# Index scores moved between the key and value products, with the query projection behind them

## The diff under test

The index keys (64 columns) and the index weights (8) share one weight unit, where each had its own before and the keys lay in it twice. The second copy of the keys is now made by a transfer on the chip. After the index queries the key products start, with one index score behind each of the eight; two, or one, follow each value product. The eight query units come after that, and the first attention score stands before the last of them. Rounds of the pick are spread over value products and query units. Four relu buffers stand where there were two.

```diff
-          ("dsa_c", 4), ("dsa_qidx", 4), ("dsa_q", 8), ("uk", 2), ("uv", 2), ("dsa_out", 8),
+          ("dsa_c", 3), ("dsa_qidx", 4), ("uk", 2), ("uv", 2), ("dsa_q", 8), ("dsa_out", 8),
...
+INDEX_WITH_VALUES = [[8], [9], [10, 11], [12], [13], [14, 15]]
-        relu_s = get("relu_s", [P, 2, T])
+        relu_s = get("relu_s", [P, 4, T])
... (ScalarE)
+            act.wait_ge(s_("kidx_ready"), 1)
+            act.dma_start(kidx[IDX_DIM:2 * IDX_DIM, :], kidx[0:IDX_DIM, :]).then_inc(s_("kidx_doubled"), 16)
... (TensorE)
+            pe.wait_ge(s_("clo_ready"), 2)
+            for i in range(8):
+                k, j = i // 4, i % 4
...
+                if k == 0:
+                    pe.wait_ge(acc_free, MT["dsa_qidx"] + j + 1)
+                else:
+                    pe.wait_ge(s_("kh_copied"), j + 1)
+                for c in range(2):
...
+                    nc.tensor.matmul(acc[j][:, 0:T], wh, c_hi[:, c, :], start=(c == 0), stop=False)
+                    nc.tensor.matmul(acc[j][:, 0:T], wh, c_lo[:, c, :], start=False, stop=False)
+                    ins = nc.tensor.matmul(acc[j][:, 0:T], wl, c_hi[:, c, :], start=False, stop=(c == 1))
...
+                index_scores(i)
+            for g in range(6):
... (value products as before)
+                for t in INDEX_WITH_VALUES[g]:
+                    index_scores(t)
...
+            for m in range(ATT_HEADS):
+                project_query(m)
+                if m == ATT_HEADS - 2:
+                    scores1(0)
             for t in range(2 * ATT_HEADS + 2):
+                if t == 1:
+                    pe.wait_ge(acc_free, MT["dsa_q"] + ATT_HEADS)
                 if t + 1 < 2 * ATT_HEADS:
                     scores1(t + 1)
                 if 1 <= t <= 2 * ATT_HEADS:
                     transpose1(t - 1)
... (VectorE)
+            take_top(0, [4, 5])
+            for m in range(ATT_HEADS - 1):
+                project_query(m)
+                if m == 0:
+                    take_top(0, [6, 7])
+                elif m < 5:
+                    take_top(1, [2 * m - 2, 2 * m - 1])
...
+                if t == 0:
+                    project_query(ATT_HEADS - 1)
```

More of the change, by code:

```diff
@@ L68 @@
 MT_OF = [("k", 4), ("v", 8), ("q", 4), ("r", 8), ("gla_out", 8), ("ffn0_in", 44), ("ffn0_out", 8),
-         ("dsa_c", 4), ("dsa_qidx", 4), ("dsa_q", 8), ("uk", 8), ("uv", 6), ("dsa_out", 8),
+         ("dsa_c", 3), ("dsa_qidx", 4), ("dsa_q", 8), ("dsa_out", 8),
          ("ffn1_in", 44), ("ffn1_out", 8), ("lru_rec", 8), ("lru_mix", 8), ("lru_out", 8),
@@ L214, in build @@
         kidx = get("kidx", [P, T])
-        widx_T = get("widx_T", [IDX_HEADS, SEQ])
+        widx_T = get("widx_T", [P, SEQ])
         widx = get("widx", [P, 2, IDX_HEADS])
@@ L615, in _ @@
             root("mix1", allt)
-            for k in range(1, 4):
+            for k in range(1, 3):
                 ahead("dsa_c", k)
@@ L628, in _, with index_relu @@
                 nc.scalar.copy(c_hi[:, n, :], c_T[:, n, :]).then_inc(s_("chi_ready"), 1)
+            def index_relu(t):
+                act.wait_ge(s_("idx_psum"), t + 1)
+                if t >= 4:
+                    act.wait_ge(s_("idx_added"), t - 3)
+                n = T if t // IDX_HEADS else T - P
+                nc.scalar.activation(relu_s[:, t % 4, 0:n], pa[t % 2][:, 0:n], ACT.Relu, scale=IDX_DIM ** -0.5)\
+                    .then_inc(s_("relu_ready"), 1)
+            for i in range(8):
+                if i % 4 == 0:
+                    ahead("uk", i // 4)
+                if i % 4 < 3:
+                    act.wait_ge(s_("kh_psum"), 3 * (i // 4) + i % 4 + 1)
+                else:
+                    act.wait_ge(units_used, FIRST["uk"] + i // 4 + 1)
+                nc.scalar.copy(kh[:, i, :], acc[i % 4][:, 0:T]).then_inc(s_("kh_copied"), 1)
+                index_relu(i)
@@ new lines, in _ @@
+            for g in range(6):
+                k, b = g // 3, g % 3
+                if b == 0:
+                    ahead("uv", k)
+                n = min(P, T - b * P)
+                if b < 2:
+                    act.wait_ge(s_("vh_psum"), 2 * k + b + 1)
+                else:
+                    act.wait_ge(units_used, FIRST["uv"] + k + 1)
+                nc.scalar.copy(vh[0:n, b, k * 512:(k + 1) * 512], acc[g % 4][0:n, :]).then_inc(s_("vh_copied"), 1)
+                for t in INDEX_WITH_VALUES[g]:
+                    index_relu(t)
@@ L630, in _ @@
             for m in range(ATT_HEADS):
                 ahead("dsa_q", m)
[L632 to L654, removed]
@@ L976, in _ @@
             gated_mlp(0, allt)
-            four("dsa_c", 0, MT["dsa_c"], 0, 0, x_hi, x_lo, allt, (x_ready, 8 * XN["mix1"]), norm=("mix1", allt))
+            for j in range(3):
+                u = FIRST["dsa_c"] + j
+                pe.wait_ge(acc_free, MT["dsa_c"] + j - 3)
+                unit(u, u % RING, acc[j][:, 0:T], x_hi, x_lo, allt, True, True,
+                     gate=(x_ready, 8 * XN["mix1"]) if j == 0 else None)
+                if j == 0:
+                    sum_squares("mix1", allt)
             for n in range(2):
@@ L982, in _ @@
             ins.then_inc(s_("css_ready"), 1)
-            four("dsa_qidx", 0, MT["dsa_qidx"], 0, 0, x_hi, x_lo, xt)
-            pe.wait_ge(acc_free, tile_read("dsa_c", 3))
+            for j in range(4):
+                u = FIRST["dsa_qidx"] + j
+                pe.wait_ge(acc_free, MT["dsa_c"] + min(j, 2) + 1)
+                unit(u, u % RING, acc[j][:, 0:SEQ], x_hi, x_lo, xt, True, True)
             for qt in range(2):
                 ins = nc.tensor.transpose(pt[:, qt * IDX_HEADS:(qt + 1) * IDX_HEADS],
-                                          widx_T[:, qt * P:(qt + 1) * P], con[0:IDX_HEADS, C_ID:C_ID + IDX_HEADS])
+                                          widx_T[64:64 + IDX_HEADS, qt * P:(qt + 1) * P],
+                                          con[64:64 + IDX_HEADS, C_ID + 64:C_ID + 64 + IDX_HEADS])
@@ L989, in _ @@
             ins.then_inc(s_("widx_psum"), 1)
-            for m in range(ATT_HEADS):
-                u = FIRST["dsa_q"] + m
[L993 to L1036, removed]
+            def index_scores(t):
+                qt, hd = t // IDX_HEADS, t % IDX_HEADS
+                n = T if qt else T - P
+                p0 = IDX_DIM * (hd % 2)
+                if t == 1:
+                    pe.wait_ge(s_("kidx_doubled"), 16)
+                if t >= 2:
+                    pe.wait_ge(s_("relu_ready"), t - 1)
+                nc.tensor.matmul(pa[t % 2][:, 0:n], qidx[p0:p0 + IDX_DIM, hd // 2, qt * P:(qt + 1) * P],
+                                 kidx[p0:p0 + IDX_DIM, 0:n], start=True, stop=True).then_inc(s_("idx_psum"), 1)
@@ new lines, in _ @@
+            pe.wait_ge(s_("clo_ready"), 2)
+            for i in range(8):
+                k, j = i // 4, i % 4
+                u = FIRST["uk"] + k
+                if j == 0:
+                    pe.wait_ge(lo_ready, u + 1)
+                if k == 0:
+                    pe.wait_ge(acc_free, MT["dsa_qidx"] + j + 1)
+                else:
+                    pe.wait_ge(s_("kh_copied"), j + 1)
+                for c in range(2):
+                    wh = w_hi[:, u % RING, (2 * j + c) * P:(2 * j + c + 1) * P]
+                    wl = w_lo[:, u % RING, (2 * j + c) * P:(2 * j + c + 1) * P]
+                    nc.tensor.matmul(acc[j][:, 0:T], wh, c_hi[:, c, :], start=(c == 0), stop=False)
+                    nc.tensor.matmul(acc[j][:, 0:T], wh, c_lo[:, c, :], start=False, stop=False)
+                    ins = nc.tensor.matmul(acc[j][:, 0:T], wl, c_hi[:, c, :], start=False, stop=(c == 1))
+                if j < 3:
+                    ins.then_inc(s_("kh_psum"), 1)
+                else:
+                    ins.then_inc(units_used, 1)
+                if i == 0:
+                    pe.wait_ge(acc_free, MT["dsa_qidx"] + 4)
+                index_scores(i)
@@ new lines, in _ @@
+            for g in range(6):
+                k, b = g // 3, g % 3
+                u = FIRST["uv"] + k
+                if b == 0:
+                    pe.wait_ge(lo_ready, u + 1)
+                keys = slice(b * P, min((b + 1) * P, T))
+                out = acc[g % 4][0:keys.stop - keys.start, :]
+                if g < 4:
+                    pe.wait_ge(s_("kh_copied"), g + 5)
+                else:
+                    pe.wait_ge(s_("vh_copied"), g - 3)
+                for c in range(2):
+                    wh = w_hi[:, u % RING, 4 * c * P:4 * (c + 1) * P]
+                    wl = w_lo[:, u % RING, 4 * c * P:4 * (c + 1) * P]
+                    nc.tensor.matmul(out, c_hi[:, c, keys], wh, start=(c == 0), stop=False)
+                    nc.tensor.matmul(out, c_lo[:, c, keys], wh, start=False, stop=False)
+                    ins = nc.tensor.matmul(out, c_hi[:, c, keys], wl, start=False, stop=(c == 1))
+                if b < 2:
+                    ins.then_inc(s_("vh_psum"), 1)
+                else:
+                    ins.then_inc(units_used, 1)
```

(63 more changed lines are left out.)

## The computation

```
proj = h @ w_in                       # q 1024, c 256, q_idx 512, k_idx 64, w_idx 8 columns
q, c, q_idx, k_idx, w_idx = jnp.split(proj, [s1, s2, s3, s4], axis=-1)
c = rmsnorm(c, g_kv)
w_idx = w_idx * IDX_HEADS ** -0.5
...
s_idx = jnp.einsum('bqhd,bsd->bqhs', qib, k_idx) * IDX_DIM ** -0.5
score = jnp.einsum('bqhs,bqh->bqs', jax.nn.relu(s_idx), wb)
score = jnp.where(admissible[None], score, -jnp.inf)
top_val, top_idx = lax.top_k(score, n_sel)          # n_sel = 64
...
p = softmax(q . (c_sel @ w_uk) * ATT_HEAD_DIM ** -0.5 + bias)   # 8 heads of 128
o = p @ (c_sel @ w_uv)                              # written for short; then o @ w_out
```

## Baseline

| what | value |
|---|---|
| median, three runs | 1293.76 us (1289.69 to 1295.01) |
| profiled execution, its time | 1291.63 us |
| its span | 1289.9 us |
| busy PE / DVE / ACT / POOL | 1247.2 (97%) / 842.0 (65%) / 678.5 (53%) / 102.9 us (8%) |
| granted clock, slices 13 and 14 of 40 (counted from 0) | 0.6 and 0.5 |
| chain that ended last | PE 85%, DVE 9%, issue 3% |

### Profiler output for the unedited kernel

One profiled execution on the slowest core, in us unless ns is written; L12 is line 12 of the kernel. 1 busy time (PEld: TensorE's weight loads), 2 busy tenths in 40 slices (PEclk: granted clock), 3 DMA queues, 4 the chain that ended last, 5 costly groups with the idle time before them and its releaser, 6 DMA issues.

```text
span 1289.9 us, 27041 instructions
## 1 busy us (share of the span) xinstructions
PE 1247.2 (97%) x9836; PEld 1200.1 (93%) x9836; DVE 842.0 (65%) x1306; ACT 678.5 (53%) x1096; POOL 102.9 (8%) x116
## 2 busy tenths in 40 slices
PE   8999999999999999999999869999999998999999
PEld 8988999999998679999999769999999876999998
DVE  5676866665568638666667897665556556766543
ACT  5534655544444436566555756565445346656432
POOL 2000200000100201000021131000000013100000
PEclk8999999999999659999999979999999989999999
DMA  7433445556655106555664436556657421556653
GB/s 240 154 99 98 147 163 176 168 177 196 191 187 163 34 6 187 183 182 190 191 203 151 144 125 185 182 190 185 195 194 245 147 82 34 181 183 190 199 194 114
DMA packets 57485, 208.10 MB, mean 161 GB/s; under 512 B 6336, under 2 KB 7488, under 8 KB 57168
## 3 DMA queue, kind: packets, MB, share of 16 engines
q1 hardware_dynamic: 57136, 204.04, 50.0%
q0 software_dynamic: 288, 3.21, 0.6%
HBM read 206.18 MB, written 1.05 MB: 161 GB/s over the span
## 4 chain that ended last, share of the span: by engine, by line
PE 85%; DVE 9%; issue 3%; ACT 2%; POOL 1%; DVEq 0%; POOLq 0%; ACTq 0%
PE acc L846 26%; PE acc L848 25%; PE acc L847 25%; DVE w_lo L1245 2%; PE acc L1072 2%; PE pa L1046 1%; PE acc L937 1%; PE pa L948 1%; POOL sqsum L403 1%; DVE t_s L1661 1%; DVE x_lo L1267 0%; DVE score L1526 0%; PE stat L1062 0%; PE pa L1170 0%; ACT w_hi L470 0%
## 5 line engine op out<-in xcount | busy, mean ns | idle before, releaser
L846 PE MATMUL acc<-x_hi,w_hi 128*128 128x256 f32 (+1 forms) x1792 | 513.7, 287 | 7.3 <-DVE x_lo L1267 3.9
L1245 DVE TENSOR_TENSOR w_lo<-w_raw,w_hi 128x1024 fp32r<-128x1024 f32 x383 | 468.9, 1226 | 75.8 <-ACT w_hi L470 75.0
L848 PE MATMUL acc<-x_hi,w_lo 128*128 128x256 f32 (+1 forms) x1792 | 509.7, 284 | 0.0
L847 PE MATMUL acc<-x_lo,w_hi 128*128 128x256 f32 (+1 forms) x1792 | 509.3, 284 | 0.0
L470 ACT CAST w_hi<-w_raw 128x1024 fp32r<-128x1024 f32 x383 | 398.5, 1045 | 183.5 <-PE acc L848 180.0
L846 PEld LDWEIGHTS acc<-x_hi,w_hi 128*128 128x128 f32 x1792 | 339.6, 190 | 13.8 <-issue 5.6
L848 PEld LDWEIGHTS acc<-x_hi,w_lo 128*128 128x128 f32 x1792 | 339.9, 190 | 0.0
L847 PEld LDWEIGHTS acc<-x_lo,w_hi 128*128 128x128 f32 x1792 | 338.5, 189 | 0.3
L848 PE MATMUL acc<-m_hi,w_lo 128*128 128x256 f32 x512 | 141.3, 276 | 0.0
L846 PE MATMUL acc<-m_hi,w_hi 128*128 128x256 f32 x512 | 141.3, 276 | 0.0
L847 PE MATMUL acc<-m_lo,w_hi 128*128 128x256 f32 x512 | 141.3, 276 | 0.0
(11 more groups left out here) (294 smaller groups left out, 1626.0 us busy)
## 6 DMA issues: line engine op xcount, KB each, us to landing
w_raw<-weights SPq DMA_DIRECT2D x383, 512.0 KB, 3.5
bias<-bias_rows POOLq DMA_DIRECT2D x1, 2048.0 KB, 8.8
h<-hT SPq DMA_DIRECT2D x4, 272.0 KB, 5.2
bias<-bias_rows POOLq DMA_DIRECT2D x1, 1088.0 KB, 5.7
outT<-h SPq DMA_DIRECT2D x4, 256.0 KB, 4.7
con<-constants SPq DMA_DIRECT2D x1, 913.0 KB, 9.2
par<-cols SPq DMA_DIRECT2D x1, 84.0 KB, 2.0
a<-w_a SPq DMA_DIRECT2D x1, 32.0 KB, 9.8
```

What stands on the lines that cost most here:

```text
L846: nc.tensor.matmul(out, wh, xh[:, k, tok], start=first and n == 0, stop=False)
L847: nc.tensor.matmul(out, wh, xl[:, k, tok], start=False, stop=False)
L848: ins = nc.tensor.matmul(out, wl, xh[:, k, tok], start=False, stop=last and n == ntiles - 1)
L1245: V.tensor_tensor(w_lo[:, slot, :], w_raw[:, slot, :], w_hi[:, slot, :].bitcast(F32), ALU.subtract)\
```

## Timing with the edit

New time over old: 1.0075, so slower.

The changed kernel takes 1301.74 us (median; 1296.41 to 1304.46), the kernel before 1291.85 us in the same comparison. The ratio is 1.0075, with a 95% interval of 1.0057 to 1.0093: slower by about 9.7 us. The profiled span went from 1289.9 to 1298.3 us.

A forecast was written before the change was run, and what follows sets the result against it. The prediction took attention to be bound by TensorE at half clock. Its terms, -19 - 2.5 - 2.8 - 2 + 5.2 + 3, came to about -18 us, giving 1276 us, range 1266 to 1298 us.

The forecast's parts named there:

- 5.2 us for the hole: Ahead of the key products: TensorE waits for the latent's low part from VectorE, formerly covered by query units; costs 5.2 us.
- 3 us for the half clock behind it: Start of the key products: idle TensorE loses its clock, so they begin at half clock, adding about 3 us.
- attention at full clock: Attention 1: dense query units ahead keep TensorE's clock full; over some 45 us of attention this returns about 19 us.
- its projection: Output projection behind attention: no longer at half clock, returning about 2.5 us more.
- VectorE's last scaling and split: Entry of attention: last query unit's scaling and weight split precede the first normalisation, possibly leaving TensorE a 2 to 3 us hole.
- One weight unit less: Index query stage: one weight unit fewer saves about 2.8 us, the distance between two index query units.
- copies of keys: Earlier copies of keys, estimated together with the shorter wait at the entry of attention to save 2 us.
- The shorter wait at the entry of attention: Entry of attention: a shorter wait, estimated together with earlier copies of keys to save 2 us.
- The rival named in the prediction: Entry of attention: a TensorE hole drops the clock, attention keeps half clock, about 1297 us; no own chance, full clock somewhat likelier.

## Afterwards

### Why the prediction was wrong

The forecast was 1276 us, 18 us faster; the kernel became about 9.7 us slower (ratio 1.0075, 1.0057 to 1.0093).

- **Main cause of the slower time: key products moved next to the index queries laid VectorE's normalisation of the latent open.** TensorE waited 5.1 us for it, and behind the hole the key products ran at half clock for about 6 us. With that normalisation moved up between the index query units, and nothing else changed, the kernel took 1292.11 us, ratio to before 1.0015 (0.9996 to 1.0033). That takes back 7.8 of the 9.7 us by the ratios. The prediction had both terms, 5.2 us for the hole and 3 us for the half clock behind it. With only the idle time filled by unused products the clock held and the stretch of key and value products shortened by 2.7 us, so the size was right too. The Trainium skill, "TensorE: Matmul & The Clock Gate", section "HAM oscillation — how this bites in real kernels", tells how a wait for data throttles TensorE, so that the next work starts slow. The trace agrees: granted 1.00 before the hole, 0.50 behind it.

- **A term was missing: an index score alone costs TensorE as much as a pair.** The prediction let the scores move for free. Before, two scores with 64 rows each, one on each half of the partitions, stood next to each other. Put between other products, the two together spread these from 0.25 to 0.88 us, and one alone did the same after the change. Twelve of sixteen now stood alone. With these put back in pairs the stretch of key and value products fell from 27.1 to 22.9 us, and the time to 1296.29 us (ratio 1.0039). The Trainium skill, "TensorEngine Tiling (Array Packing)", section "Key Properties", says that different tiles of the array can load weights and multiply in parallel. The trace agrees: four records in 0.52 us where two took 0.51 us, and the first records of both scores of a pair begin within 0.02 us.

- **The step that failed: attention at full clock, 19 us, and its projection, 2.5 us.** Attention kept 0.50 to its end, as before. The mechanism was right and the entry was misjudged. The prediction gave VectorE's last scaling and split there 2 to 3 us and held the full clock somewhat likelier. But query units with picks among them lay 3.7 us apart on VectorE (without picks 1.94 us) against TensorE's 2.84 us. So VectorE also came late to these two, and TensorE was nearly empty for 5 us (0.82, 0.51 and 0.98 us busy in three stretches of 2 us). With TensorE kept busy by unused products there, the clock held through attention and the projection, and the time was 1281.59 us (ratio 0.9938), by the ratios about 17.7 us less than the changed kernel; attention took 27.4 us in place of 45.3. So the return was real and near its forecast size, and the hole at the entry alone kept it away. It explains the missed gain, not the loss against the kernel before, which ran attention at half clock as well.

- **Smaller terms.** One weight unit less brought its 2.7 us: VectorE reached the last index query unit at 376.94 us and not at 379.64 us. The waits for copies of keys, 1.2 us before, are gone. The shorter wait at the entry of attention did not come: TensorE's two waits there were 1.8 and 1.9 us, against 1.6 and 1.6 us before.

- **The rival named in the prediction is what happened:** VectorE late at the entry, and attention at half clock to its end. Its hole of 2 to 3 us was one of nearly 5 us. Its 1297 us, 3.4 us slower by its own terms, lacked the index scores alone, 4.2 us by the stretch in pairs. With them it comes to 7.6 us slower, against the 9.7 us measured.

The sum by these numbers: -2.7 for the unit, -1.2 for the copies, +5.1 for the hole, +2.7 for the slow start and +4.2 for the scores is +8.1 us, and +8.6 us with the longer waits at the entry. The two profiled spans differ by 8.4 us, and attention's first transposition begins 8.1 us later (437.02 against 428.95 us), so the loss lies ahead of attention. No run joined the edits, so whether their gains add up is not shown.

### What to carry to other kernels

Before moving work of TensorE, ask what it was hiding: the query units had covered a chain of VectorE that the key products then waited for, and they had kept the clock up. A stage that starts behind a hole of some microseconds may pay half clock for its whole length, as attention did here, so count the other engine's lag at the entry, unit by unit, against TensorE's pace. Small products on different halves of the rows should stay next to each other when they are interleaved with others.

### What was not expected of the hardware

The same attention work held either clock. Entered at half clock, it stayed there for over 40 us with TensorE's records busy 10.00 of 10 us; entered at full clock, it stayed at 1.00 with 3.94 of 4 us busy.

How long the half clock lasted behind the same hole also differed. It was back at about 388 us in the changed kernel's profile, some 6 us after the key products began. With the same code up to there, in the run whose entry of attention was kept busy, it was still 0.50 in 394 to 396 us, over 15 us after they began; the stretch to the first query unit took 31.3 us there and not 27.1. What decides this is open.
